# Constant matmuls in the norm gaps of a two-layer trunk

## The diff under test

A helper issues n matmuls of the constant ones (128x128) with the constant rope table (128x512), float32, into the first bank of PSUM set 0. It is called with 5 before the first sums of gap2 and of tail, with 2 between the second sums and the first spread, with 3 after the first spread, and with 8 after the second spread, in gap2 and in head, ahead of the first products of up and of p1. Before the call with 5 and the call with 8 in head, TensorE waits until set 0 is empty. Nothing reads what the helper writes.

```diff
+            def filler(n):
+
+                for _ in range(n):
+                    pe.matmul(ps[:, 0, :], ones, rope, start=True, stop=True)
+
             def output_sums(L, phase, n_sum, n_diag, xy, sq2, src):
 
+                begin(L, phase, 0, 0)
+                filler(5)
                 sum_over_partitions(L, phase, 1, 0, n_sum + 1)
...
                         last = pe.matmul(ps[:, 6, at:at + 1], part[:, BLOCK_COL[b]:BLOCK_COL[b] + P], ones[:, 0:1], start=True, stop=True)
                 last.then_inc(set_full[3], 1)
+                filler(2)
                 spread(L, phase, 2, 0, n_diag + 1, src)
+                filler(3)
...
             with pe.Fori(0, DEPTH) as L:
                 spread(L, "head", 1, 0, L * NDIAG + 1, diag_next)
+                begin(L, "p1", 0, 0)
+                filler(8)
...
                 output_sums(L, "gap2", L * NSUM + 2, L * NDIAG + 3, out_xy_sum, out_sq2_sum, diag_up)
                 spread(L, "gap2", 1, 1, L * NDIAG + 5, diag_up2)
+                filler(8)
```

## The program it belongs to

```python
def trunk_layer(x, mod, lp, row, col, ctx):
    sh1, sc1, g1, sh2, sc2, g2 = jnp.split(mod[:, None, :], 6, axis=-1)
    h = rmsnorm(x, lp['pre_mix_g']) * (1.0 + sc1) + sh1
    mix, c_kv, k_pe = token_mixing(h, lp, row, col, ctx)      # four branches, gates, w_out
    x = x + g1 * rmsnorm(mix, lp['post_mix_g'])
    h = rmsnorm(x, lp['pre_ffn_g']) * (1.0 + sc2) + sh2
    x = x + g2 * rmsnorm(conv_ffn(h, lp), lp['post_ffn_g'])   # ffn_up, 3-tap conv, silu gate, ffn_down
    return x, c_kv, k_pe
```

## The kernel as it stood

| | before |
|---|---|
| median of 3 runs | 2635.96 us |
| profiled execution, its own time | 2635.17 us |
| its span | 2633.4 us |
| TensorE matmul busy | 2392.4 us (91%) |
| VectorE busy | 1829.6 us (69%) |
| GpSimd busy | 1332.7 us (51%) |
| ScalarE busy | 554.3 us (21%) |
| mean granted TensorE clock | 0.958 |

### Profiler output for the unedited kernel

The page is one execution under the profiler, slowest core; times in us unless marked ns, Lnnn a source line. Parts: engine busy times, 40 slices in busy tenths (PEclk is TensorE's granted clock), DMA queues, the critical chain, the costliest instruction groups (busy, mean ns, idle before and its releaser), DMA issues.

```text
span 2633.4 us, 44454 instructions
## 1 busy us (share of the span) xinstructions
PE 2392.4 (91%) x14854; PEld 2217.1 (84%) x14854; DVE 1829.6 (69%) x2386; ACT 554.3 (21%) x989; POOL 1332.7 (51%) x1254
## 2 busy tenths in 40 slices
PE   5897989999997999999969788899999799999996
PEld 5894548999987999999969645699999699999986
DVE  7658765554488888976673886645536898989566
ACT  1202442111121111123221144410112211111232
POOL 1458214555552656565435861155555346556551
PEclk9997999999998999999979989899999799999997
DMA  5210003333330323322212001143333223333221
GB/s 217 59 55 13 29 22 96 96 115 122 113 99 29 120 88 123 92 73 71 64 48 77 27 11 40 37 125 94 114 122 96 66 81 106 110 94 94 68 64 52
DMA packets 100491, 212.04 MB, mean 81 GB/s; under 512 B 10208, under 2 KB 17824, under 8 KB 100384
## 3 DMA queue, kind: packets, MB, share of 16 engines
q1 hardware_dynamic: 83680, 149.02, 19.4%
q10 hardware_dynamic: 16704, 61.66, 6.4%
HBM read 207.71 MB, written 2.93 MB: 80 GB/s over the span
## 4 chain that ended last, share of the span: by engine, by line
PE 54%; DVE 19%; DVEq 14%; issue 4%; ACT 4%; DMA 2%; POOL 1%; ACTq 1%; POOLq 0%; SPq 0%
PE ps L537 35%; PE ps L881 8%; DVEq L1388 3%; DVEq L1810 3%; PE ps L753 3%; DVE ada_part L1385 3%; PE ps L557 2%; DVEq L1816 2%; DVE x L1409 1%; PE ps L699 1%; DVE sq_sum L1313 1%; DVEq L1666 1%; DVE yb L1407 1%; PE ps L570 1%; DVE up_y L1808 1%
## 5 line engine op out<-in xcount | busy, mean ns | idle before, releaser
L474 POOL TENSOR_SCALAR w_hi<-w_raw 128x512 fp32r<-128x512 f32 x552 | 382.4, 693 | 1153.9 <-PE ps L537 226.6
L478 POOL TENSOR_TENSOR w_lo<-w_raw,w_hi 128x512 fp32r<-128x512 f32 (+2 forms) x576 | 779.5, 1355 | 83.0 <-issue 4.6
L537 PE MATMUL ps<-h_hi,w_hi 128*128 128x322 f32 x2688 | 626.5, 314 | 20.9 <-POOL w_lo L478 20.9
L537 PE MATMUL ps<-h_lo,w_hi 128*128 128x322 f32 x2688 | 622.0, 313 | 0.0
L537 PE MATMUL ps<-h_hi,w_lo 128*128 128x322 f32 x2688 | 618.8, 312 | 0.0
L537 PEld LDWEIGHTS ps<-h_hi,w_hi 128*128 128x128 f32 x2688 | 453.3, 190 | 26.0 <-POOL w_lo L478 24.6
L537 PEld LDWEIGHTS ps<-h_hi,w_lo 128*128 128x128 f32 x2688 | 456.6, 190 | 0.0
L537 PEld LDWEIGHTS ps<-h_lo,w_hi 128*128 128x128 f32 x2688 | 456.6, 190 | 0.0
L1385 DVE SCALAR_TENSOR_TENSOR ada_part<-ada_raw,cond,ada_part 128x384 f32<-128x384 f32 x448 | 342.1, 804 | 17.1
L1813 DVE SCALAR_TENSOR_TENSOR up_y<-up_x,par,up_y 128x644 f32<-128x644 f32 x176 | 214.7, 1259 | 13.9 <-issue 12.7
L1830 DVE TENSOR_TENSOR a_lo<-act,a_hi 128x644 fp32r<-128x644 f32 x80 | 128.4, 1609 | 107.3 <-ACT a_hi L1261 104.2
(11 more groups left out here) (261 smaller groups left out, 3709.9 us busy)
## 6 DMA issues: line engine op xcount, KB each, us to landing
w_raw<-in_w_lin_dram SPq DMA_DIRECT2D x360, 256.0 KB, 2.6
ada_raw<-in_w_ada_dram ACTq DMA_DIRECT2D x32, 1536.0 KB, 6.8
w_raw<-in_w_merge_dram SPq DMA_DIRECT2D x144, 256.0 KB, 2.7
ada_pre<-in_w_ada_dram ACTq DMA_DIRECT2D x4, 2048.0 KB, 18.1
w_raw<-in_w_merge_dram SPq DMA_DIRECT2D x48, 128.0 KB, 2.0
pw<-in_w_pair_dram SPq DMA_DIRECT2D x8, 640.0 KB, 3.9
x<-in_x_dram ACTq DMA_DIRECT2D x8, 322.0 KB, 14.8
out_y_dram<-x SPq DMA_DIRECT2D x8, 322.0 KB, 2.3
```

The source lines that it names most:

```text
L474: pool.tensor_scalar(w_hi[:, s, 0:n * P], raw, 1.0, 0.0, ALU.mult, ALU.add)
L478: last = pool.tensor_tensor(w_lo[:, s, part], w_raw[:, s, part], w_hi[:, s, part], ALU.subtract)
L537: last = pe.matmul(ps[:, 2 * s + j, 0:HALF], w, a[:, j * HALF:(j + 1) * HALF], start=(k == 0 and i == 0), stop=(k == total - 1 and i == 2))
```

## Timing with the edit

The kernel needs nearly the same time, 0.15% more.

In 19 runs against 19 of the kernel before, the change takes 2642.47 us (2635.97 to 2649.29) against 2638.36 us; the ratio is 1.0015, with a 95% interval of 1.0008 to 1.0022. It is slower, by about 4 us. Forecast were 2635 us and a small gain.

What follows compares the result with a forecast made beforehand. VectorE was taken to set the pace; 2.2 us won in two gaps and 0.8 at the end made minus 3 us, less 2 for places where the clock falls again: 2635 us, range 2629.5 to 2641.

Steps and rivals of the forecast that it cites:

- if the clock holds: First sum ahead of up: after five fillers, ten passes take 1.2 us instead of 2.27; VectorE's chain starts 1.1 us earlier.
- the 2.2 us of gain: The two gaps ahead of up: 1.1 us won in each by the faster first sum, 2.2 us together.
- The way to slower: Clock falls during thin sums; half-clock fillers push both spreads back 1 to 2 us in five places: 2642 us; slower 0.15.
- its wait for parameters: Between the layers: VectorE waits for parameters until 1337.2 us, so nothing is gained there.
- The end of the kernel: Last gap: 3.4 us pause, 4.3 us fillers; 0.9 lost, 0.5 won on sum, 1.2 on spread: minus 0.8 us.
- a warm weight group buys nothing: First weight group after a gap: VectorE sets the pace, so matmuls that start it faster gain nothing by themselves.
- What the prediction drew from these passes: From 29.69 us on: 60 passes in 12.94 us, the slow pace; one- and two-column passes do not raise the clock.

Runs made afterwards that it cites:

- second trace of the change: The full change run once more, unaltered, against the kernel before: 2640.66 us (11 runs), ratio 1.0012 (1.0003 to 1.0021).

## Afterwards

### Why the prediction was wrong

Forecast were a gain of about 1 us and 2635 us, in a range of 2629.5 to 2641; measured were a loss of 0.15%, about 4 us, and 2642.47 us. Some 2.4 us of the distance are no effect of the change: the kernel before had 2635.96 us in the 3 runs that the forecast started from and 2638.36 in the 19 that the change was compared with.

In what follows, the first update is VectorE's first multiplication that updates x, which needs the first spread copied out by ScalarE; the last h_lo is the last low part of h that the next weight group waits for. Both are counted from the end of the last weight product before the gap and compared with the kernel before.

The main cause of the loss are the two fillers that stand in TensorE's queue between the sums and the first spread. With them alone the kernel was slower by 0.23% (2642.57 against 2635.94 us); with only them taken out of the full change it took 2635.83 us, where the full change in the same series was 2640.66 and the kernel before 2638.11. TensorE runs its matmuls in order. The two fillers take 3.76 us at half clock, and the spread waits behind them. VectorE, which before went straight from its second diagonals into the update of x, now waits 1.06 us (layer 1, first trace of the change) for the spread to be copied. In the two gaps ahead of up the first update of x ends 1.2 us late in the second trace of the change, 0.14 and 1.14 us late in the first. The Trainium skill, page "TensorE: Matmul & The Clock Gate", section "Step-by-step: what each phase is for", says that matmuls stay in program order and only weight loads are pulled ahead; by these rows the trace agrees.

**The step that failed: "if the clock holds" for the first sum, and 1.1 us for it.** The prediction took the clock as full for the first sum because the five fillers end close before it, and counted 1.1 us in each of the two gaps ahead of up. With the five fillers alone the clock was at half when the sum ran, after a pause of only 2.26 us: the sum took 2.26 us as before, and the kernel 2636.04 against 2635.94 us. In the traces of the full change it was slow in three of the four such gaps and fast in one (1.25 us). The term was also too large where the clock held. VectorE was still busy with its own sums and had waited only 0.79 us for TensorE's, so its norm chain began 0.6 us earlier and not 1.1. Without the two fillers, in such a gap, the first update came 0.50 us earlier and the last h_lo still 0.12 us later. So the 2.2 us of gain were not there, and the fillers behind the sums ran at half clock.

**The way to slower was named, but weighed too little.** The prediction described this very mechanism (clock falls during the thin sums, two fillers take 3.4 us, the spreads come late) as its strongest other side, at 1 to 2 us in five places and 2642 us. It gave a loss of over 0.2% a chance of 0.15; the measured 0.15% lies in the band of 0.2% to either side, which had 0.72. Two fillers took 3.76 us. What the prediction did not price is the slack: before the change the copy of the first spread was done 1.3 us before VectorE wanted it ahead of up. The first update was 1.1 to 1.2 us late in three of the four gaps ahead of up. In the fourth, where the clock held for the first sum, VectorE was ready 1.4 us earlier than before and waited 1.43 us for the spread, so that the fillers took the whole gain. Between the layers VectorE begins its update late for another reason, put down to its wait for parameters, and the last h_lo is 0.2 and 0.6 us late. So the forecast of 2642 us for this side, close to the measured time, is in part luck: fewer places lost time, and the kernel before had itself become slower.

**The end of the kernel: the number was right, the way partly luck.** Forecast were minus 0.8 us: 0.9 lost by a later start of the first sum, 0.5 won on it and 1.2 won on a faster spread. The first update ends 14.38 us after the last product, for 15.07 before: minus 0.69. The first sum did start 0.7 us later and took 1.17 us for 1.70. But nothing was won on the spread: its copy was done 1.65 us before VectorE wanted it before the change, and in the full change it was done 0.35 us later than before. With the five fillers alone the spread ran at half clock and the gain was the same 0.69 us. It comes from the second sums, for which VectorE had waited 0.81 us and now does not wait.

**That a warm weight group buys nothing was right, and it seems to cost a little.** With only the eight fillers of each gap the group starts at full clock, and its last h_lo is 0.2 to 0.4 us later than before. GpSimd gets weight slots back earlier, and VectorE's additions beside its splits take up to 1.77 us for 0.83. In time the cost is not told from nothing: that kernel took 2637.76 against 2635.94 us, ratio 1.0005 (0.9996 to 1.0013).

**The sum by the trace.** In the second trace of the change the last h_lo is late by 1.58 us (layer 0), 0.63 us (between the layers) and 1.32 us (layer 1), and the end gains 0.70: 2.8 us. The ratio of 1.0012 of that series is 3.2 us. In the first trace, a fast execution, the same sum is 1.3 us. The head of layer 0, where only eight fillers were added, adds 0.1 to 0.2 us in both (counted from its first sum). Still open is the part of the three fillers ahead of the second spread: without the two alone the ratio was 0.9995 (0.9986 to 1.0004), without the two and the three 1.0008 (0.9999 to 1.0016), in different series and with intervals that overlap. In the traces of the full change ScalarE's copy of the second spread ends just when VectorE wants it, with a wait of at most 0.16 us.

### What to carry to other kernels

Filler work belongs behind whatever the waiting engine needs next. Ahead of it, in a queue that runs in order, it turns from free into a wait as soon as it runs longer than the slack, and it has to be sized for half clock. Price the slack first, here 1.3 us between the end of the spread's copy and VectorE's need of it. The same goes for a hoped gain: making one engine's step 1.1 us shorter gives the next engine no more than it waits for that step, here 0.8 us. And where another engine sets the pace of the next stage, a warm TensorE has nothing to give: the mean clock rose from 0.958 to 0.970 and the kernel was slower.

### What the runs showed of the hardware

The granted clock was at half, and fell, while TensorE was busy. In the gap of layer 1 it was 0.50 in a stretch in which one-column passes filled all 4.00 us. Between the layers of the same execution it fell in a stretch in which TensorE was busy for all of 2.00 us, with one-column passes and then the first fillers (stretch, its length, the busy time of TensorE's matmuls and weight loads, VectorE, ScalarE and GpSimd, then the granted clock):

```profile
1328.00:1330.00 2.00, 1.43 (x13) 1.43 (x13) 1.54 (x5) 0.00 (x0) 1.68 (x3) 1.00 0.14 53
1330.00:1332.00 2.00, 2.00 (x11) 1.49 (x11) 1.61 (x6) 0.00 (x0) 1.81 (x5) 0.72 0.49 131
```

Behind two fillers of 512 columns at half clock it rose: in the two gaps ahead of up the spread behind them ran its long part in 1.02 us instead of 1.91. The Trainium skill, page "TensorE: Matmul & The Clock Gate", section "What's actually happening", says that the throttled state is the default and activity releases it; the traces agree in that it rose behind the wide fillers, and differ in that it stayed at half through a stretch which one-column passes filled.

Before the change, 60 two-column passes in a row took 12.94 us at the start of the kernel, 0.216 us each. One-column passes took 0.227 us each at a granted clock of 0.50 and 0.125 us in the fast sums, so this looks like the slow pace. The granted clock itself does not show it: the profile's rows give 1.00 for these passes, and also for 73 to 76 us, where pairs of products took the slow 0.74 us for 0.46 at full clock. What the prediction drew from these passes rests on their duration alone.

The clock did not always fall at the same place. With the same five fillers and a pause of 2.25 and 2.27 us it fell before the first sum in one gap and after it in another, so that the first sum took 2.26 or 1.25 us in the same program.
